# mLSTM chunk and state products in three rounded passes for heads 0 to 6, and the query product behind the previous head's y

**Profile.** How to read it: one execution, slowest core, us unless ns; L and a number is a source line. 1 busy time by engine, 2 the same in 40 slices (tenths; PEclk the granted TensorE clock), 3 DMA queues, 4 the chain that set the end, 5 groups by cost and what they waited for, 6 DMA issues and landing times.

```text
span 1970.8 us, 28968 instructions
## 1 busy us (share of the span) xinstructions
PE 1940.2 (98%) x11964; PEld 1817.0 (92%) x11964; DVE 1189.1 (60%) x1855; ACT 736.2 (37%) x1084; POOL 112.1 (6%) x121
## 2 busy tenths in 40 slices
PE   6999999999999999999999999999999999999998
PEld 4999999999998888899999999999999999998887
DVE  5688888544654376777666544426767666454344
ACT  6677775222234355343333322322111222324322
POOL 0032312000020000010010000000000000000000
PEclk9999999999999999999999999999999999999999
DMA  8212211633235554132222233271444444525554
GB/s 313 70 50 67 64 52 49 240 132 121 90 99 173 178 166 150 58 103 68 68 79 76 68 113 96 77 232 56 140 143 153 153 153 153 113 82 185 179 171 144
DMA packets 247014, 240.01 MB, mean 122 GB/s; under 512 B 16296, under 2 KB 211936, under 8 KB 246768
## 3 DMA queue, kind: packets, MB, share of 16 engines
q1 hardware_dynamic: 242000, 225.63, 36.6%
q0 software_dynamic: 4736, 12.65, 1.8%
q10 hardware_dynamic: 160, 0.05, 0.0%
HBM read 189.63 MB, written 48.66 MB: 121 GB/s over the span
## 4 chain that ended last, share of the span: by engine, by line
PE 93%; ACT 2%; DVE 2%; DMA 1%; issue 1%; SPq 1%; DVEq 0%; ACTq 0%
PE psum_groups L132 33%; PE psum_groups L1288 20%; PE psum_groups L1968 8%; PE psum_extra L1968 6%; PE psum_groups L1978 5%; PE psum_extra L1978 3%; PE psum_groups L2772 3%; PE psum_extra L2765 3%; PE psum_groups L2774 3%; PE psum_groups L746 1%; PE psum_groups L1066 1%; PE psum_groups L1989 1%; PE psum_groups L150 1%; PE psum_groups L2732 1%; PE psum_groups L1055 1%; PE psum_extra L1080 1%
## 5 line engine op out<-in xcount | busy, mean ns | idle before, releaser
L1288 PE MATMUL psum_groups<-w_out,y_tile_hi 128*128 128x512 f32 x1008 | 317.5, 394 | 0.0
L132 PE MATMUL psum_groups<-h_hi,w_hi 128*128 128x384 f32 x1296 | 312.1, 348 | 1.0 <-ACT v_rest L2199 0.7
L132 PE MATMUL psum_groups<-h_lo,w_hi 128*128 128x384 f32 x1296 | 296.4, 336 | 0.0
L132 PE MATMUL psum_groups<-h_hi,w_lo 128*128 128x384 f32 x1296 | 296.3, 336 | 0.0
L132 PEld LDWEIGHTS psum_groups<-h_hi,w_hi 128*128 128x128 f32 x1296 | 230.6, 189 | 7.6 <-issue 3.3
L132 PEld LDWEIGHTS psum_groups<-h_lo,w_hi 128*128 128x128 f32 x1296 | 232.7, 188 | 0.0
L132 PEld LDWEIGHTS psum_groups<-h_hi,w_lo 128*128 128x128 f32 x1296 | 232.2, 188 | 0.0
L1288 PEld LDWEIGHTS psum_groups<-w_out,y_tile_hi 128*128 128x128 f32 x1008 | 189.6, 188 | 42.4
L1288 PE MATMUL psum_groups<-w_out,y_tile_lo 128*128 128x512 f32 x504 | 198.1, 393 | 0.0
L1288 PEld LDWEIGHTS psum_groups<-w_out,y_tile_lo 128*128 128x128 f32 x504 | 94.8, 188 | 20.9
L309 DVE TENSOR_TENSOR y_tile_lo<-y_tile_raw,y_tile_hi 128x512 fp32r<-128x512 f32 x126 | 80.0, 685 | 33.9 <-ACT y_tile_hi L305 33.5
(11 more groups left out here) (496 smaller groups left out, 3909.3 us busy)
## 6 DMA issues: line engine op xcount, KB each, us to landing
y_tile_raw<-y_scratch SPq DMA_DIRECT2D x126, 256.0 KB, 2.9
w_raw<-in_w_in_o SPq DMA_DIRECT2D x44, 512.0 KB, 10.1
w_raw<-in_w_in_e SPq DMA_DIRECT2D x32, 512.0 KB, 4.0
w_mod_rest<-in_w_mod SPq DMA_DIRECT2D x4, 4096.0 KB, 15.6
y_scratch<-mixed_y POOLq DMA_DIRECT2D x16, 576.0 KB, 3.2
v_rows<-value_scratch SPq DMA_DIRECT2D x8, 1152.0 KB, 13.4
y_scratch<-out_gate SPq DMA_DIRECT2D x8, 1152.0 KB, 14.3
w_out_raw<-in_w_out_e SPq DMA_DIRECT2D x16, 512.0 KB, 5.2
```

The lines of the kernel that those rows point to most:

```text
L132: ins = pe.matmul(PS[:, group, j, 0:JW], w[:, slot, k * P:(k + 1) * P], h(k0 + k)[:, j * JW:(j + 1) * JW], start=start and k == 0 and m == ...
L1288: ins = pe.matmul(bank(n), y, w[part], start=k == 0 and m == 0, stop=k == 2 * KC - 1 and m == 2)
```

**Timings so far.**

| | before |
|---|---|
| median of 3 runs | 1972.46 us (1972.31 to 1972.96) |
| the profiled execution's own time | 1972.35 us |
| its span in the profile | 1970.8 us |
| granted TensorE clock, share of full speed | 0.998 |
| TensorE matmul (PE) busy | 1940.2 us, 98% |
| VectorE (DVE) busy | 1189.1 us, 60% |
| ScalarE (ACT) busy | 736.2 us, 37% |
| chain that ended last, by engine | PE 93%, ACT 2%, DVE 2% |
| stretch 1360 to 1660 us (heads), of 300 us: PE, DVE, ACT busy | 300.0, 201.2, 66.9 us |

**Computes.**

```python
def step(carry, xs):
    C, n, m = carry
    ...
    s = jnp.einsum('bhtd,bhsd->bhts', qc, kc) * jnp.exp(dmat - m_row[..., None])
    w_inter = jnp.exp(m_inter - m_row)
    num = (jnp.einsum('bhts,bhsv->bhtv', s, vc)
           + w_inter[..., None] * jnp.einsum('bhtd,bhdv->bhtv', qc, C))
    den = jnp.sum(s, axis=-1) + w_inter * jnp.einsum('bhtd,bhd->bht', qc, n)
    hc = num / jnp.maximum(jnp.abs(den), jnp.exp(-m_row))[..., None]
    ...
    C_new = decay[..., None, None] * C + jnp.einsum('bhs,bhsd,bhsv->bhdv', wk, kc, vc)
    n_new = decay[..., None] * n + jnp.einsum('bhs,bhsd->bhd', wk, kc)
    return (C_new, n_new, m_new), hc
```

**Modification.** For heads 0 to 6 the values, the weighted keys and the weighted scores are split into high (`HI`, by ScalarE) and low (`LO`, by VectorE, in place) float32r parts, and each chunk and state product is made in three passes of 258 columns; head 7 keeps the float32 products. Queries, keys, values and gates have one buffer now. The values are loaded in two parts behind steps 6 and 8 of the head before. The product of queries and carry moves behind `finish_y` and signals `q_ready`, which the next evacuation of queries and step 1 wait for. The four passes of the next head's exponents stand behind steps 1, 2, 4 and 5.

```diff
@@ mlstm
+        VHI = sb("v_rows_hi", [P, NT, DVP], F32R, at=z)
+        KWHI = sb("k_rows_hi", [P, 2, T], F32R, at=z)
+        DMHI = sb("decay_matrix_hi", [P, 2, T], F32R, at=z)
...
+        QT, KT = sb("q_t", [P, T], at=z), sb("k_t", [P, T], at=z)
+        VLO = sb("v_rows_lo", [P, NT, DVP], F32R, at=list(z))
+        V = sb("v_rows", [P, NT, DVP], at=z)
...
+        V_PARTS = (((0, 1), (3, 7)), ((1, 3), (7, 9)))
+        q_ready = (tok_ready, 1)
+        def rounded(h):
+            return h < H - 1
@@ on_sync, body
                 if qkv and ml:
-                    sp.wait_ge(*((y_out, h * 16 - 16) if post else (d_args, 1)))
-                    load_gate(h, 1 - p)
+                    if not post:
+                        sp.wait_ge(d_args, 1)
                     load_weights_of(j, p)
...
-                    sp.dma_start(V[p][:, :, 0:DV], v_dram[j].rearrange("(t p) c -> p t c", p=P)).then_inc(v_in[0], 16)
...
+                if qkv and ml:
+                    if post:
+                        sp.wait_ge(y_out, h * 16)
+                    load_gate(h)
+                    for part, s in enumerate((6, 8)):
+                        multiplied(sp, h, s)
+                        load_values(j, part)
@@ on_tensor, step
                     pe.wait_ge(p_ready, h + 1)
-                    k_rows_out(pe, h)
-                    pe.wait_ge(*since(v_in, 16 * (h + 1)))
+                    if rounded(h):
+                        pe.wait_ge(kw_lo, 2 * h + 2)
+                    else:
+                        k_rows_out(pe, h)
                     if post:
                         pe.wait_ge(post_out, h * 5)
+                if s < 2:
+                    if rounded(h):
+                        pe.wait_ge(v_lo, 4 * h + 2 * s + 2)
...
                 if s == 1:
                     pe.wait_ge(c_in, h * 64 + 64)
+                    pe.wait_ge(*since(q_ready, h + 1))
+                def products(bank, left, left_hi, left_lo, t, stop):
+                    if not rounded(h):
+                        return pe.matmul(bank[:, 0:DV1], left, V[:, t, 0:DV1], start=True, stop=stop)
+                    for m, (x, v) in enumerate(((left_hi, VHI), (left_hi, VLO), (left_lo, VHI))):
+                        ins = pe.matmul(bank[:, 0:DVP], x, v[:, t, :], start=m == 0, stop=stop and m == 2)
+                    return ins
...
-                        pe.matmul(KV[d][:, 0:DV1], KW[:, d, t * P:(t + 1) * P], V[q][:, t, :], start=True, stop=True
-                                  ).then_inc(kv_done, 1)
+                        products(KV[d], KW[:, d, cols], KWHI[:, d, cols], KWLO[:, d, cols], t, True).then_inc(kv_done, 1)
...
-                    ins = pe.matmul(NUM[d][:, 0:DV1], DM[q][:, d, cols], V[q][:, t, :], start=True, stop=s == 0)
+                    ins = products(NUM[d], DM[q][:, d, cols], DMHI[:, d, cols], DMLO[q][:, d, cols], t, s == 0)
@@ on_scalar
+            def values_hi(h, part):
+                act.wait_ge(*since(v_in[part], 32 * (h + 1)))
+                for t0, t1 in V_PARTS[part]:
+                    act.activation(VHI[:, t0:t1, 0:DV], V[:, t0:t1, 0:DV], ACT.Copy).then_inc(v_hi, 1)
+            def k_rows_hi(h):
+                k_rows_out(act, h)
+                for d in range(2):
+                    act.activation(KWHI[:, d, :], KW[:, d, :], ACT.Copy).then_inc(kw_hi, 1)
+            def scores_hi(h, q):
+                if h:
+                    multiplied(act, h - 1, 8)
+                for r, (t0, t1) in enumerate(ROUNDS):
+                    act.wait_ge(ks_out, h * 3 + r + 1)
+                    w = slice(t0 * P, t1 * P)
+                    act.activation(DMHI[:, :, w], DM[q][:, :, w], ACT.Copy).then_inc(p_hi, 1)
@@ on_scalar, body
                 if ml:
+                    if rounded(h):
+                        values_hi(h, 0)
                     w_split_hi(act, *pair(j, jobs(j)[0] + 1))
...
                     weigh_k(h)
+                    if rounded(h):
+                        k_rows_hi(h)
+                        scores_hi(h, 1 - p)
+                        values_hi(h, 1)
...
                     if n == 0:
-                        ins = act.activation(by_bank(QT[p][:]), group, ACT.Copy, scale=float(DK) ** -0.5)
+                        if ml:
+                            act.wait_ge(*since(q_ready, h + 1))
+                        ins = act.activation(by_bank(QT[:]), group, ACT.Copy, scale=float(DK) ** -0.5)
@@ on_vector, weigh_scores and after
-                dve.wait_ge(carry_in, h * 32 + 32)
-                ch.link(dve.tensor_tensor(QW[:], QW[:], QT[q][:].unsqueeze(1).to_broadcast([P, 2, T]), ALU.mult))
                 dve.wait_ge(ks_out, h * 3 + 3)
+                if rounded(h):
+                    for d in range(2):
+                        dve.wait_ge(kw_hi, 2 * h + d + 1)
+                        dve.tensor_tensor(KWLO[:, d, :], KW[:, d, :], KWHI[:, d, :].bitcast(F32), ALU.subtract).then_inc(kw_lo, 1)
+                    for r, (t0, t1) in enumerate(ROUNDS):
+                        dve.wait_ge(p_hi, h * 3 + r + 1)
+                        w = slice(t0 * P, t1 * P)
+                        ins = dve.tensor_tensor(DMLO[q][:, :, w], DM[q][:, :, w], DMHI[:, :, w].bitcast(F32), ALU.subtract)
+                    ch.link(ins)
                 dve.sem_inc(p_ready, 1)
+            def carry_queries(h):
+                dve.wait_ge(carry_in, h * 32 + 32)
+                dve.tensor_tensor(QW[:], QW[:], QT[:].unsqueeze(1).to_broadcast([P, 2, T]), ALU.mult).then_inc(q_ready[0], 1)
+            def values_lo(h, part):
+                for n, (t0, t1) in enumerate(V_PARTS[part]):
+                    dve.wait_ge(v_hi, 4 * h + 2 * part + n + 1)
+                    dve.tensor_tensor(VLO[:, t0:t1, 0:DV], V[:, t0:t1, 0:DV], VHI[:, t0:t1, 0:DV].bitcast(F32), ALU.subtract
+                                      ).then_inc(v_lo, 1)
@@ on_vector, body
                 elif qkv:
+                    values_lo(h, 0)
                     split(1)
                     head_scalars(h)
                     weigh_scores(h, q)
                     if post:
-                        finish_y(h - 1, p)
+                        finish_y(h - 1)
+                    values_lo(h, 1)
+                    carry_queries(h)
                     steps(0)
                     split(2)
...
```

More of the change, by code:

```diff
@@ L2500, in o_z_gates @@
                 "early_sum": early_sum}
-    DV1 = DV + 1
+    DV1, DVP = DV + 1, DV + 2
     SEQ0 = 37
@@ L2508, in mlstm @@
         z = [h_at]
-        by_parity = [(sb(f"q_t_{p}", [P, T], at=z), sb(f"k_t_{p}", [P, T], at=z)) for p in range(1)]
-        V0 = sb("v_rows_0", [P, NT, DV1], at=z)
-        DM0 = sb("decay_matrix_0", [P, 2, T], at=z)
+        VHI = sb("v_rows_hi", [P, NT, DVP], F32R, at=z)
+        KWHI = sb("k_rows_hi", [P, 2, T], F32R, at=z)
+        DMHI = sb("decay_matrix_hi", [P, 2, T], F32R, at=z)
+        assert z[0] >= h_at + EARLY * 8 * D + 4 * 2 * 2 * 4 * P
+        QT, KT = sb("q_t", [P, T], at=z), sb("k_t", [P, T], at=z)
+        VLO = sb("v_rows_lo", [P, NT, DVP], F32R, at=list(z))
+        V = sb("v_rows", [P, NT, DVP], at=z)
         last_at = list(z)
@@ L2514, in mlstm @@
         TZ = sb("z_tanh", [P, T], at=last_at)
-        G = [sb(f"out_gate_{p}", [P, 2 * T], at=z) for p in range(2)]
-        V1 = sb("v_rows_1", [P, NT, DV1], at=z)
-        by_parity.append((sb("q_t_1", [P, T], at=z), sb("k_t_1", [P, T], at=z)))
+        DMLO = [sb("decay_matrix_lo_0", [P, 2, T], F32R, at=list(z))]
+        DM0 = sb("decay_matrix_0", [P, 2, T], at=z)
+        G = sb("out_gate", [P, 2 * T], at=z)
         TOK = sb("token_scalars", [P, 3, 2, H, NT], at=z)
@@ L2529, in mlstm @@
         z = [rest]
+        DMLO.append(sb("decay_matrix_lo_1", [P, 2, T], F32R, at=list(z)))
         DM1 = sb("decay_matrix_1", [P, 2, T], at=z)
         QW = sb("q_carry", [P, 2, T], at=z)
+        KWLO = sb("k_rows_lo", [P, 2, T], F32R, at=list(z))
         KW = sb("k_rows", [P, 2, T], at=z)
         HS = sb("h_rows", [P, NT, DV], at=z)
-        QT, KT = ([t[n] for t in by_parity] for n in range(2))
-        V = [V0, V1]
         DM = [DM0, DM1]
+        V_PARTS = (((0, 1), (3, 7)), ((1, 3), (7, 9)))
+        kw_hi, kw_lo, p_hi, v_hi, v_lo = (sem(s) for s in (
+            "k_rows_hi_ready", "k_rows_lo_ready", "scores_hi_ready", "v_rows_hi_ready", "v_rows_lo_ready"))
+        q_ready = (tok_ready, 1)
+        def rounded(h):
+            return h < H - 1
         BANK = [PS[:, 1, 0], PS[:, 1, 1], PS[:, 1, 2], PX[:, 0], PX[:, 1]]
@@ L2555, in mlstm @@
         chain = sem("mlstm_dve_chain")
-        k_weighted, v_in = (mod_turned, 6), (mod_rows, 2 + GU + V_UNITS)
+        k_weighted, v_in = (mod_turned, 6), [(mod_rows, 2 + GU + V_UNITS), (sem("v_rows_1278_loaded"), 0)]
         def first_tile(j):
@@ L2630, in context_state, with store_y, load_values, load_gate @@
                                      CC[:, d, DV:DV1]).then_inc(cc_out, 16)
-            def store_y(h, p):
+            def store_y(h):
```

(103 more changed lines are left out.)

**Predicted.** The prediction took TensorE as the bound in heads 0 to 6. About 16 us saved by cheaper products, against 18 to 20 us of new TensorE waits, gave a slightly slower 1976 us, range 1964 to 1989.

**Outcome.** About level: a run takes 0.47% more time than it did.

The changed kernel took 1982.86 us (median of 5 runs, 1981.24 to 1983.87) where the kernel before took 1972.96 us (5 runs, 1972.31 to 1975.13): a ratio of 1.0047, with a 95% interval of 1.0033 to 1.0062.

What follows compares the result with a forecast made beforehand.

Steps and rivals of the forecast that it cites:

- the side: Whole kernel: slower by over 0.2%, chance 0.43, against 0.30 for within 0.2% and 0.27 for faster.
- The passes are cheaper: TensorE, heads 0 to 6: three passes take 0.36 us against 0.43 us, about 16 us saved over 238 products.
- VectorE's added work comes before the query product, and the single query buffer makes TensorE wait for it: Between heads: 8.2 us of low parts delay the query product; TensorE waits 18 to 20 us in all.
- The missing term: the clock: Absent from the prediction, which counted TensorE's waits between heads as 18 to 20 us without any clock loss.
- Late loads: Value loads: halves that land late would add to TensorE's waiting loss; no size given.
- slack on VectorE: Between heads: VectorE's queue shorter than summed, TensorE stands about 1.3 us per head; 9 us lost, 16 gained, 1965 us.

**Why the prediction was right on the side and 7 us short.**

The prediction was 1976 us, likeliest slower, and 1982.86 us was measured, where the kernel before took 1972.96 us. Its steps:

- **The passes are cheaper.** It had a float32 product at 0.43 us, three rounded passes at 0.36 us and about 16 us saved in 238 products. After the change three passes took 0.36 us by their starts, 0.07 us less for each of 238 products, 16.7 us. With float32 products put back, a head at full clock took 54.52 us where it took 52.35 us with the passes, and TensorE's wait in it was 0.29 us shorter: again 0.07 us a product. This step was right.
- **VectorE's added work comes before the query product, and the single query buffer makes TensorE wait for it.** The estimate was 8.2 us a head of low parts, and a wait of 2.5 to 3 us in heads 1 to 6 and 2 us in head 0, 18 to 20 us in all. The trace shows low parts of 1.55 (values) + 2.63 (keys) + 2.69 (scores) + 1.29 (values) = 8.2 us, and waits of 2.60 to 2.62 us in heads 1 to 6 and 3.35 us in head 0, 19.0 us. Head 0's wait was taken 1.35 us too short; the sum still lay in the range given. This is the main cause of the loss, and it is shown from both sides: with the wait taken away, VectorE's work kept, the kernel took 1962.6 us; with only the scores' low part (2.69 us a head) taken away it took 1958.34 us. Both are faster than the kernel before, and in both the clock stayed full in this stage, so these gains hold the wait and the clock together.
- **The missing term: the clock.** The prediction took TensorE's waits at their own length. After four of the seven the granted clock was at half for some 3.4 us, and TensorE's passes started 0.21 us apart instead of 0.12. Heads behind a fall took 53.9 us and the others 52.35 us, so each fall cost 1.56 us, 6.2 us in all. That is nearly the whole difference between 1976 and 1982.86 us. The kernel before had no such fall in this stretch, where TensorE's only wait was one of 0.7 us; nor had the two kernels in which the wait was gone.
- **Late loads, and slack on VectorE.** The prediction named value loads that land late as a further loss, and a shorter VectorE queue as the way to the other side. Neither came: the values landed 3.2 us (median) after their issue and no wait for one of these loads shows in the trace, and VectorE's queue was as long as summed, 18.9 us from the first low part to the end of the query product against 18.6 us.

The gain was thus real and lost at another place: -16.7 us of products, +19.0 us of waits, +6.2 us of clock, together +8.5 us against +8.9 us between the spans of the two profiled executions. The query product's place is not the whole fault. With it ahead of the low parts, as before, TensorE waited instead for the previous head's y and the kernel took 1985.91 us; a part of that wait, 1.26 of 3.06 us in one head, came from carry rows that had not landed yet. The stretch between two heads had room for the query product and the y on VectorE, but not for 8.2 us more, as long as a buffer ties the next job to the end of that queue.

**What to carry to other kernels.**

When work moves from the bound engine to one with slack, add it up in the stretch where it must run, not over the span: VectorE was 63% busy here and still too late once a head, by 2.6 us. When a second buffer is given up for space, look for the consumer that now releases the first, and see what stands ahead of it in its engine's queue. And a wait of the bound engine can cost more than its length: price the clock behind it too.

**What the runs showed of the hardware.**

The granted clock fell to half behind waits of about 2.6 us, but not behind all: in the changed kernel behind four of seven (2.60 to 3.35 us), with the query product early behind six of seven (there a wait of 2.12 us was followed by a fall and one of 3.06 us was not), with float32 products and waits of 2.3 and 3.06 us behind none. The Trainium skill says in "TensorE: Matmul & The Clock Gate", section "HAM oscillation — how this bites in real kernels", that waits for DMA between tiles throttle TensorE again so that the next tile starts cold. The trace of the changed kernel shows the same behind waits for ScalarE, but in four of seven cases alone. Behind the other three waits, of 2.60 to 2.62 us, the clock stayed full, so which wait does it cannot be told from its length alone, and no run here settles it.
